# A skewed relative-position bias built on chip from shifted one-hot tables instead of through DRAM

### What does this kernel compute?

```python
def reference(x, mem, rel_bias, ...):
    h = rmsnorm(x, ln_mix[l])
    hq, hf, hi, hg, mq, mk, mv, ga, gb = jnp.split(h @ w_in[l], IN_OFFSETS, axis=-1)
    ya = hgrn2(hq, hf, hi, hg, lb_all[l], hg_norm[l])
    yb = moba(mq, mk, mv, rel_bias)
    z = jax.nn.sigmoid(ga) * (ya @ w_up_a[l]) + jax.nn.sigmoid(gb) * (yb @ w_up_b[l])
    x = x + z @ w_out[l]
    x = x + cross_attn(...)
    x = x + peer(...)            # 32 expert rows gathered per partition
    return rmsnorm(x, ln_final)

# in moba, whose one block holds all 256 tokens:
s_own = q @ k.T * scale
s_own = s_own + bias_tab[:, t5_bucket(maximum(dist_own, 0))]   # dist = query - key
s_own = where(dist_own >= 0, s_own, -inf)
```

### What does the change do?

The table product is replaced. GpSimd spreads the 33 x 8 bias table into a zeroed tile in which, for each octet `a` of the 32 queries, only the columns of that octet are filled; PE multiplies it by the one-hot table shifted by 8 columns an octet and sums the four octets in a bank. What is left of the shift, 0 to 7 columns by the query's place in its octet, is made by three steps on GpSimd (4, 2 and 1 columns), each blending a tile with its shifted self by a per-partition bit. The DRAM tensors and their DMAs are gone.

```diff
-USES = [... ("bias", [7], "bias_read", 1), ...
+USES = [... ("bias", [7, 6], "bias_read", 2), ...
 @block.gpsimd
-            pool.wait_ge(S("bias_read"), 1)
-            nc.gpsimd.tensor_copy(many_rows, across(rows[0:MB_H, 0:ROW_OWN], OWN)).then_inc(S("rows_many"), 1)
-            pool.dma_start(past_rows.ap(), rows[0:MB_H, ROW_OWN:ROW]).then_inc(S("rows_out"), 16)
-            pool.wait_ge(S("rows_many"), 1)
-            pool.dma_start(own_rows.ap(), many_rows).then_inc(S("rows_out"), 16)
-            pool.wait_ge(S("rows_out"), 32)
-            for j in range(MB_J):
-                q = slice(j * OWN, (j + 1) * OWN)
-                per = OWN * ROW_OWN
-                skew = bass.AP(tensor=own_rows, offset=j * MB_G * per + OWN - 1, ap=[[ROW_OWN - 1, OWN], [per, MB_G], [1, OWN]])
-                pool.dma_start(e["bias"][q, :, 0:OWN], skew).then_inc(S("bias_here"), 16)
-                skew = bass.AP(tensor=past_rows, offset=j * MB_G * (ROW - ROW_OWN), ap=[[1, OWN], [ROW - ROW_OWN, MB_G], [1, PAST]])
-                pool.dma_start(e["bias"][q, :, OWN:], skew).then_inc(S("bias_here"), 16)
+            step(nc.gpsimd.memset(flat(octet_lhsT[0:BUCKETS + 1]), 0.0))
+            pool.wait_ge(S("bias_in_here"), 32)
+            heads = relb[0:BUCKETS + 1, :].rearrange("p (j g) -> p g j", g=MB_G)
+            for a in range(OWN // OCTET):
+                for g in range(MB_G):
+                    nc.gpsimd.tensor_copy(by_octet[0:BUCKETS + 1, g, a, :, a, :], over(heads[:, g], OCTET)).then_inc(S("octets_ready"), 1)
+            pool.wait_ge(S("pack_here"), 16)
+            pool.wait_ge(S("bias_read"), 2)
+            for b in range(FINE):
+                by = OCTET >> (b + 1)
+                left = by - 1
+                ...
+                nc.gpsimd.tensor_scalar(shifted[:, :, own], wide[:, :, own_by], is_clear, None, ALU.mult)
+                step(nc.gpsimd.tensor_scalar(shifted[:, :, past], wide[:, :, past_by], is_set, None, ALU.mult))
+                nc.gpsimd.tensor_scalar(wide[:, :, own], wide[:, :, own], is_set, None, ALU.mult)
+                step(nc.gpsimd.tensor_scalar(wide[:, :, past], wide[:, :, past], is_clear, None, ALU.mult))
+                ends = (e["bias"][:, :, 0:OWN], e["bias"][:, :, OWN:]) if b == FINE - 1 else (wide[:, :, own], wide[:, :, past])
+                nc.gpsimd.tensor_tensor(ends[0], wide[:, :, own], shifted[:, :, own], ALU.add)
+                last = nc.gpsimd.tensor_tensor(ends[1], wide[:, :, past], shifted[:, :, past], ALU.add)
+                ...
 @block.tensor
-            mm(ps[0:MB_H, 0:ROW], relb[0:BUCKETS + 1, :], onehot_sb[0:BUCKETS + 1, :], True, True).then_inc(S("bias_full"), 1)
+            pe.wait_ge(S("octets_ready"), MB_G * (OWN // OCTET))
+            octets = range(OWN // OCTET)
+            for g in range(MB_G):
+                for a in octets:
+                    at = OWN - OCTET * (a + 1)
+                    mm(ps[g][:, 0:OWN_W], octet_lhsT[0:BUCKETS + 1, g, a, :], onehot_sb[0:BUCKETS + 1, at:at + OWN_W], a == 0, a == octets[-1])
+                for a in octets:
+                    at = ROW_OWN + OCTET * a
+                    last = mm(ps[g][:, OWN_W:OWN_W + PAST_W], octet_lhsT[0:BUCKETS + 1, g, a, :], onehot_sb[0:BUCKETS + 1, at:at + PAST_W],
+                              a == 0, a == octets[-1])
+                last.then_inc(S("bias_full"), 1)
 @block.scalar
-            nc.scalar.activation(rows[0:MB_H, :], banks[BANKS_OF["bias"][0]][0:MB_H, 0:ROW], ACT.Copy).then_inc(S("bias_read"), 1)
+            for g in range(MB_G):
+                act.wait_ge(S("bias_full"), g + 1)
+                nc.scalar.activation(wide[:, g, :], banks[BANKS_OF["bias"][g]][:, 0:OWN_W + PAST_W], ACT.Copy).then_inc(S("bias_read"), 1)
 @block.vector
-            dve.wait_ge(S("bias_here"), 16 * 2 * MB_J)
+            dve.wait_ge(S("bias_ready"), 1)
```

More of the change, by code:

```diff
@@ L59 @@
 PIECES = sum(COUNT.values())
-PACK = [("gains", 4 * KD), ("hg_lower", 2 * HG_H), ("valid", TT), ("eps", 1), ("ident", P), ("key_no", PK)]
+OCTET = 8
+FINE = 3
+OWN_W = OWN + OCTET - 1
+PAST_W = PAST + OCTET - 1
+PACK = [("gains", 4 * KD), ("hg_lower", 2 * HG_H), ("valid", TT), ("eps", 1), ("ident", P), ("key_no", PK), ("place_bits", 2 * FINE)]
 PACK_AT = {}
@@ L69 @@
 FIRST_OF = [0, 1, 8, 16, 24]
-USES = [("same", [3], "same_read", 1), ("bias", [7], "bias_read", 1), ("hf", [1, 2], "hf_read", 2),
+USES = [("same", [3], "same_read", 1), ("bias", [7, 6], "bias_read", 2), ("hf", [1, 2], "hf_read", 2),
         ("ssx", [0], "ssx_read", 1), ("x_own", [4], "x_own_read", 1),
@@ L115, in build_layer @@
         relb = sb("relb", MB_H)
-        rows = sb("rows", ROW)
         sum_sq = sb("sum_sq", T)
@@ L181, in build_layer @@
         mem_junk = flat(memT)[:, 0:D]
-        many_rows = flat(memT)[0:MB_H, 0:OWN * ROW_OWN].rearrange("p (q m) -> p q m", q=OWN)
+        by_octet = flat(memT)[:, D:2 * D].rearrange("p (g a j b i) -> p g a j b i", g=MB_G, a=OWN // OCTET, j=MB_J, b=OWN // OCTET)
+        octet_lhsT = flat(memT)[:, D:2 * D].rearrange("p (g a q) -> p g a q", g=MB_G, a=OWN // OCTET)
+        wide = flat(memT)[:, 0:MB_G * (OWN_W + PAST_W)].rearrange("p (g c) -> p g c", g=MB_G)
+        shifted = flat(memT)[:, D:D + MB_G * (OWN_W + PAST_W)].rearrange("p (g c) -> p g c", g=MB_G)
         e["z"], e["zT"] = arena[:, k_at:k_at + T], arena[:, k_at + T:k_at + 2 * T].rearrange("p (k t) -> p k t", k=KD)
@@ L190, in build_layer @@
         valid_col, eps, ident, key_no = packed_view("valid"), packed_view("eps"), packed_view("ident"), packed_view("key_no")
+        place_bit = packed_view("place_bits", FINE)
         ln_few, hg_few, valid_few = few_sb[0:4, 0:T], few_sb[0:4, T:T + HG_D], few_sb[0:1, T + HG_D:]
         r0, minus_r0, r1, ss1, r2, ss2, r_o, ss_o, r_y, ss_y = (stat[:, 20 + i:21 + i] for i in range(10))
-        own_rows = nc.dram_tensor("own_rows", (MB_H, OWN, ROW_OWN), f32, kind="Internal")
-        past_rows = nc.dram_tensor("past_rows", (MB_H, ROW - ROW_OWN), f32, kind="Internal")
         banks = [ctx.enter_context(nc.psum_tensor(f"bank{i}", [P, 512], f32)) for i in range(8)]
@@ L209, in build_layer @@
             S(r)
-        for n in ["pack_here", "relb_neg", "bias_in_here", "few_here", "group_ready", "mask_ready", "rows_many", "rows_out", "bias_here", "near_here",
-                  "mem_here", "out_done", "ones_ready", "restart_ones", "pool_ready", "f_ready", "k_ready",
+        for n in ["pack_here", "relb_neg", "bias_in_here", "few_here", "group_ready", "mask_ready", "octets_ready", "pool_chain", "bias_ready", "near_here",
+                  "mem_here", "out_done", "ones_ready", "pool_ready", "f_ready", "k_ready",
                   "eidx_ready", *[f"last_v_here{i}" for i in range(LAST)], "bias_full", "xg_ready", "sum_sq_ready", "ssx_full", "S_full", "Q_ready",
@@ L257, in _, with step @@
         def _(pool):
+            steps = [0]
+            def step(ins):
+                steps[0] += 1
+                ins.then_inc(S("pool_chain"), 1)
+                pool.wait_ge(S("pool_chain"), steps[0])
             nc.gpsimd.memset(ones[:, :], 1.0).then_inc(S("ones_ready"), 1)
             nc.gpsimd.memset(relb[:, :], NEG).then_inc(S("relb_neg"), 1)
-            nc.gpsimd.memset(flat(e["restart"]), 1.0).then_inc(S("restart_ones"), 1)
-            pool.wait_ge(S("restart_ones"), 1)
+            step(nc.gpsimd.memset(flat(e["restart"]), 1.0))
@@ new lines, in _ @@
+            pool.wait_ge(S("bias_in_here"), 32)
[8 more added lines that the diff above has]
+                left = by - 1
+                own, past = slice(0, OWN + left), slice(OWN_W, OWN_W + PAST + left)
+                own_by, past_by = slice(by, by + OWN + left), slice(OWN_W + by, OWN_W + by + PAST + left)
+                is_set, is_clear = place_bit[:, 0, b:b + 1], place_bit[:, 1, b:b + 1]
+                nc.gpsimd.tensor_scalar(shifted[:, :, own], wide[:, :, own_by], is_clear, None, ALU.mult)
[5 more added lines that the diff above has]
+                last = nc.gpsimd.tensor_tensor(ends[1], wide[:, :, past], shifted[:, :, past], ALU.add)
+                if b < FINE - 1:
+                    step(last)
+                else:
+                    last.then_inc(S("bias_ready"), 1)
@@ L382, in _ @@
             mm(ps[:, 0:P], tokens[0:OWN, :], tokens[0:OWN, :], True, True).then_inc(S("same_full"), 1)
-            ps = open_banks("bias")[0]
+            ps = open_banks("bias")
             pe.wait_ge(S("bias_in_here"), 32)
-            mm(ps[0:MB_H, 0:ROW], relb[0:BUCKETS + 1, :], onehot_sb[0:BUCKETS + 1, :], True, True).then_inc(S("bias_full"), 1)
+            pe.wait_ge(S("octets_ready"), MB_G * (OWN // OCTET))
[9 more added lines that the diff above has]
+                last.then_inc(S("bias_full"), 1)
             pe.wait_ge(S("xg_ready"), 2)
@@ L595, in _ @@
                 nc.scalar.activation(xsq[:, 4 * i * T:4 * (i + 1) * T], flat(x_sb[:, 4 * i:4 * i + 4]), ACT.Square).then_inc(S("xsq_ready"), 1)
-            act.wait_ge(S("bias_full"), 1)
```

(9 more changed lines are left out.)

### What did one profiled run look like?

One profiled execution on the slowest core, in us unless ns is written; L12 is line 12 of the kernel. 1 busy time (PEld: TensorE's weight loads), 2 busy tenths in 40 slices (PEclk: granted clock), 3 DMA queues, 4 the chain that ended last, 5 costly groups with the idle time before them and its releaser, 6 DMA issues.

```text
span 294.3 us, 3899 instructions; the slowest of 8 cores (291.6 to 294.3 us)
## 1 busy us (share of the span) xinstructions
PE 190.0 (65%) x1616; PEld 101.1 (34%) x1616; DVE 114.4 (39%) x275; ACT 41.9 (14%) x111; POOL 45.3 (15%) x55
## 2 busy tenths in 40 slices
PE   2399999399999986667788849360175342433244
PEld 0288887254474453202574317120010000000001
DVE  0900689125043042000210105719895545445362
ACT  2300313001028021011001102010210000000003
POOL 2432010000000000000000001771077325300000
PEclk9999999758999999755768855655555555555555
DMA  7999999999999999999999999999999999999950
GB/s 185 309 333 308 351 323 345 333 335 347 335 345 325 350 335 341 334 334 341 340 335 334 329 361 296 324 321 351 334 344 344 339 345 345 343 337 345 304 201 23
DMA packets 14165, 94.21 MB, mean 320 GB/s; under 512 B 1775, under 2 KB 2168, under 8 KB 3268
## 3 DMA queue, kind: packets, MB, share of 16 engines
q1 hardware_dynamic: 8784, 60.00, 60.8%
q0 software_dynamic: 5216, 33.89, 34.1%
q10 hardware_dynamic: 148, 0.08, 0.1%
HBM read 93.76 MB, written 0.20 MB: 319 GB/s over the span
## 4 chain that ended last, share of the span: by engine, by line
DMA 58%; PE 25%; DVE 6%; SPq 6%; issue 3%; ACT 1%; POOL 1%; DVEq 0%
DMA ring<-in_weights 24%; DMA ring<-in_experts,arena 22%; PE bank L316 20%; DMA ring<-in_subkeys 12%; SPq L246 5%; PE bank L566 1%; DVE arena L948 1%; SPq L249 1%; POOL ring L283 1%; DVE arena L877 1%; PE bank L420 1%; PE bank L509 1%; PE bank L468 1%; DVE arena L874 1%; ACT arena L607 0%
## 5 line engine op out<-in xcount | busy, mean ns | idle before, releaser
L316 PE MATMUL bank<-ring,arena 128*32 128x256 f32 (+3 forms) x704 | 71.6, 431 | 13.7 <-DMA ring<-in_weights 9.5
L566 PE MATMUL bank<-ring,arena 128*32 128x256 f32 x256 | 34.4, 634 | 57.0 <-DVE arena L942 57.0
L283 POOL DMA_INDIRECT ring<-in_experts,arena x34 | 35.4, 1041 | 176.7 <-DVE arena L895 137.7
L948 DVE SCALAR_TENSOR_TENSOR arena<-ring,arena 128x1024 f32<-128x1024 f32 x32 | 39.2, 1226 | 33.1 <-DMA ring<-in_experts,arena 32.9
L316 PEld LDWEIGHTS bank<-ring,arena 128*32 128x32 f32 (+1 forms) x704 | 33.7, 130 | 47.0 <-issue 25.1
L566 PEld LDWEIGHTS bank<-ring,arena 128*32 128x32 f32 x256 | 6.5, 141 | 84.7 <-DVE arena L942 84.7
L316 PE MATMUL bank<-arena,ring 128*128 128x256 f32 x128 | 31.0, 408 | 5.2 <-DMA ring<-in_weights 5.2
L316 PEld LDWEIGHTS bank<-arena,ring 128*128 128x128 f32 x128 | 26.2, 206 | 10.4 <-issue 6.3
L316 PE MATMUL bank<-ring,xg 128*32 128x256 f32 x192 | 16.5, 486 | 11.3 <-DMA ring<-in_weights 11.1
L713 ACT ACTIVATE arena<-arena 128x1 f32<-128x1 f32 x32 | 6.5, 203 | 70.9 <-DVE arena L948 70.9
L316 PEld LDWEIGHTS bank<-ring,xg 128*32 128x32 f32 x192 | 6.0, 127 | 19.7 <-DMA ring<-in_weights 15.3
(11 more groups left out here) (178 smaller groups left out, 153.9 us busy)
## 6 DMA issues: line engine op xcount, KB each, us to landing
ring<-in_weights SPq DMA_DIRECT2D x54, 1024.0 KB, 33.0
x_sb<-in_xT SPq DMA_DIRECT2D x2, 512.0 KB, 6.3
mem_sb<-in_mem SPq DMA_DIRECT2D x1, 1024.0 KB, 37.1
ring<-in_subkeys SPq DMA_DIRECT2D x2, 512.0 KB, 33.9
ring<-in_experts,arena POOLq DMA_INDIRECT x34, 30.0
arena<-past_rows POOLq DMA_DIRECT2D x4, 56.0 KB, 7.6
out<-arena SPq DMA_DIRECT2D x1, 128.0 KB, 1.7
pack<-in_packed SPq DMA_DIRECT2D x1, 93.5 KB, 2.2
```

The lines of the kernel that those rows point to most:

```text
L283: pool.indirect_dma_start(dst, None, table, bass.IndirectOffsetOnAxis(ap=index.bitcast(u32), axis=0)).then_inc(here, 16)
L316: return nc.tensor.matmul(o, lhsT, rhs, start=start, stop=stop)
L566: last = nc.tensor.matmul(y[j * OWN:(j + 1) * OWN, 0:T].rearrange("p (b c) -> p b c", c=P), l["cd"][:, n % 4, :], v[:, j], start=False, st ...
L948: STT(out=l["junk"], in0=ring[:, slot(n), 0:D], scalar=1.0, in1=l["H"], op0=ALU.mult, op1=ALU.mult, accum_out=l["dots"][:, n:n + 1]).then_ ...
```

### What were the times without the change?

| what | value |
|---|---|
| time, median of 3 runs | 295.86 us (295.49 to 297.02) |
| the profiled execution's own time, and the span of its slowest core | 297.2 us, 294.3 us |
| spans of the 8 cores | 291.6 to 294.3 us |
| moved by DMA, mean rate | 94.21 MB, 320 GB/s |
| DMA packets, of them under 512 B | 14165, 1775 |
| busy PE, PEld, DVE, ACT, POOL | 190.0, 101.1, 114.4, 41.9, 45.3 us |
| chain that ended last, share by engine | DMA 58%, PE 25%, DVE 6%, SPq 6%, issue 3% |
| busy share of the DMA engines, 40 slices, in tenths | 7999999999999999999999999999999999999950 |

### What happened to the run time?

Faster: a run takes 1.0% less time than it did.

| what | before | after |
|---|---|---|
| time, median of 6 runs each | 296.44 us (295.49 to 298.28) | 293.42 us (292.64 to 293.88) |
| ratio, 95% interval | | 0.9896 (0.9876 to 0.9917) |
| the profiled execution's own time, and the span of its slowest core | 297.2 us, 294.3 us | 293.88 us, 292.0 us |
| mean span of the 8 cores in it | 293.4 us | 290.2 us |
| bytes, packets | 94.21 MB, 14165 | 93.89 MB, 13846 |

The changed kernel is faster by 1.04%, 3.1 us (2.5 to 3.7). The span, the busy times and the lines that follow are those of core 0, its slowest; the rows of before were taken on core 4, the slowest there.

What follows compares the result with a forecast made beforehand. The DMA engines were taken to bound the kernel. Removing the round trip was to save 1.0 us for its bytes and 0.3 us for its short pieces, a sum of -1.3 us, giving 294.6 us, range 293.2 to 296.0.

Steps and rivals of the forecast that it cites:

- Bound by DMA, other engines only eat a backlog: Whole kernel: DMA engines nearly always busy; other engines' work moves the end only if it uses up the queued weights' backlog.
- The size of the round trip: Ten bias transfers to DRAM and back: 1.0 us for 0.335 MB at 320 GB/s, plus 0.3 us, together -1.3 us.
- its short packets: Round trip's transfers made of short pieces: 0.3 us counted beyond the 1.0 us for their bytes.
- a deficit: Slices 2 to 4, 7 to 29 us: 317 GB/s against 338 later; 0.47 MB, 1.4 us if all the round trip's.
- The bias is not waited for: VectorE reads the bias only after the score products, at 64 us; its shorter latency brings nothing.
- The added work was cheap: Kernel start: PE products 3.7 us, ending near 10.5 us; two ScalarE evictions about 0.45 us; GpSimd shift steps 5 to 7 us.
- The stated way to a slower end: GpSimd copies near 1 us each, first projection some 5 us late, part survives the backlog: 297.4 us; slower had 0.08.
- within 0.5%: Whole kernel's time within 0.5% of the kernel before: chance 0.50.
- faster by over 0.5%: Whole kernel's time more than 0.5% below the kernel before: chance 0.42.

### Why was the prediction right in its kind and too small in size?

**What made the kernel faster** is the DMA engines' time of the ten small transfers that carried the bias to DRAM and back. DMA bounds the kernel almost from start to end: a stream of 94 MB keeps the 16 engines near 100% busy. The packets of the round trip held them for 1.87 us each, and without them the weight stream is 1.7 us ahead from 30 us on and stays ahead. It was tested in both directions. With the round trip put back into the changed kernel, all gain was gone (ratio to the kernel before 0.9997, 0.9976 to 1.0019). With the round trip merely left out of the kernel before, one fill of the bias with zeros in its place, the ratio was 0.9921 (0.9897 to 0.9944). The spans of the eight cores, averaged over all runs, shrank by 2.4 us (2.1 to 2.6) then and by 2.5 us (2.1 to 2.9) with the whole change.

**Bound by DMA, other engines only eat a backlog: right.** The prediction held that only DMA time reaches the end, since weights are queued some 30 us ahead. The changed kernel's PE starts its first projection 5.5 us later, and the kernel ends sooner. With the added products made twice it starts 16 us later, at 28 us, and the time was 292.91 us beside 293.57 us of the changed kernel. The queue paid for it: the median weight piece took 33.0 us from issue to landing in the kernel before, 25 to 28 us in the changed kernel and 17 to 19 us with the products made twice (the last two on one chip, as medians of the single cores; another trace of the changed kernel has 21 to 32 us).

**The size of the round trip: the term that was mis-sized.** The prediction took 1.0 us for 0.335 MB at the mean rate and 0.3 us for its short packets, 1.3 us in all, though it saw a deficit that would have allowed 2.4. It gave most of that deficit, in 7 to 29 us, to the start of the kernel; but the rate from 22 to 29 us rose from 308 to 337 GB/s once the transfers were gone. The DMA records give 1.87 us: 128 reads of 512 and 3,584 B alone took 1.59 us an engine, 0.12 and 0.28 us a packet of the one and the other kind (0.47 x 16 / 64 and 1.12 x 16 / 64); a packet of 8 KB took 0.39 us. So what the packets took beyond their bytes was near 0.9 us, not 0.3. It is no fixed price of a short packet: the median packet of 512 B took 0.027 us, and a slow tenth of 0.43 us and more raised the mean. Why some are slow is not shown. Three round trips added to the changed kernel after 52 us cost 5.4 us in mean span against the kernel without any, 1.8 us each, and their packets took 1.4 us each, so a trip costs there too, though less than the early one. A load of 48 packets of 8 KB at the early place cost about 2 us in place of the 1.15 us that the usual duration of such packets gives.

**From 1.3 to 3.1 us.** The measured gain was 3.1 us (2.5 to 3.7), in a second measurement 2.6 us (1.6 to 3.5), and 2.3 us (1.7 to 3.0) with the round trip alone left out. The mean spans of the cores narrow it to 2.5 us (2.1 to 2.9) for the change and 2.4 us (2.1 to 2.6) for the round trip alone, in a kernel where PE idles near 52 us as before. So the round trip explains the whole gain of that size, and nothing is left that PE would have to explain. Some 1.9 us of it is shown by the packets' durations and 1.7 us by the stream at 30 us. The trace of the kernel before seems to allow more, with a lead of 2.2 to 2.3 us from 58 MB on; but it is of an execution at 297.2 us, above its median, in which the packets of 4 KB and more that both kernels move took 276.7 us an engine against 276.1 in the changed kernel. Against the trace with the round trip put back, which has the transfers and the new work on PE, the changed kernel's lead is 1.3 to 1.8 us. Why the kernel gains some 0.5 us more than the packets took stays open, and so does the rest up to the 3.1 us of the first measurement, which may be scatter.

**The bias is not waited for: right, but it did not come earlier.** The prediction held that a shorter latency of the bias would bring nothing. The bias lay ready at 34 us and was read at 61 us, when the score products were done. In the kernel before it had landed by 31.7 to 33.7 us, so its latency was not shorter at all; the shift steps, put at an end near 19 us, ended at 34 us.

**The added work was cheap: wrong on PE and GpSimd, without consequence.** PE's sixteen products were priced at 3.7 us, to end at 10.5 us, before the first weights; they took 9.8 us and ended at 17.57 us. The price per column came from the steady stretch of a later projection. Here PE ran at half the pace of that stretch, which accounts for most of the miss, and the products of 39 columns took longer than their columns (both below). The eight copies took 2.25 us. The shift steps were put at 5 to 7 us and took 16.1 us (18.27 to 34.33).

**The stated way to a slower end happened and cost nothing.** The prediction's rival was a first projection 5 us late through slow copies, with 297.4 us. The lateness came (17.57 us instead of 12.11), but chiefly through the products; the copies moved their start by 2.1 us, from 5.65 to 7.73 us. It went first into PE's idle time near 52 us: PE was busy for 4.06 of the 10 us from 50 us on in the kernel before and for all 10 in the changed one. What was left went into the 33 us by which weights are issued ahead of their landing. With the round trip put back beside all the new work, the kernel took what the kernel before took.

**The odds.** 294.6 us was forecast with the range 293.2 to 296.0, and "within 0.5%" as the likeliest; the time was 293.42 us, 1.04% below, and "faster by over 0.5%" had been given 0.42. The mis-sized term alone moved it over that border. That the time still lies inside the range, 0.2 us from its lower end, is in part luck: the forecast was subtracted from 295.86 us of three runs, and six runs gave 296.44 us, so it missed the gain by 1.8 us and the time by 1.2.

### What carries over to other kernels?

In a kernel whose DMA engines are busy throughout, price a transfer by the summed duration of its packets over 16 engines, at their durations in the trace, not by its bytes over the mean rate: here 0.33 MB took 1.9 us and not 1.0. Take that as a floor: the kernel gained about 2.4 us, and 48 added long packets, priced at 1.15 us, cost about 2. That a small round trip's latency is hidden says nothing of its cost, and what replaces it on idle engines can be several times dearer than planned and still be free, as long as the loads are issued further ahead than it delays them: here 16 us of lateness were free with 33 us of queue. Test it from both sides: take the transfers out alone, and put them back alone.

### What did the runs show of the hardware?

**PE began at half rate, and the granted clock of the profile does not show it.** Of the changed kernel, PE alone in two windows of its first projection (us, busy time, instructions, granted clock, DMA share, GB/s):

```profile
17.70:22.30 4.60, 4.60 (x11) 1.00 1.03 338
23.30:33.30 10.00, 10.00 (x48) 1.00 0.98 336
```

Eleven passes of 256 columns in 4.6 us are 0.42 us each, and 48 in 10 us are 0.21 us each (the counts rounded by the windows' edges). The same two paces stand on both sides of a recorded step of the clock later in that trace, where passes of this shape start 0.427 us apart at the granted clock 0.50 (1.2 GHz) and 0.216 us apart at 1.00 (2.4 GHz):

```profile
137.90:138.90 1.00, 1.00 (x4) 0.50 1.03 336
139.30:141.40 2.10, 2.10 (x11) 1.00 1.05 335
```

The clock column says 1.00 in both early windows, because the first clock record of that core is at 22.9 us; ahead of it nothing is recorded. In the kernel before the same step was at 17.9 us. Work put at the very start of a kernel is priced from rows at the start.

**Narrow products are not priced by their columns.** At this pace a pass of 231 columns took 0.385 us, from start to start, and one of 39 columns 0.213 us. The Trainium skill, page "TensorE: Matmul & The Clock Gate", section "LDWEIGHTS (loading the stationary operand)", says that a weight load takes its time by the columns of the stationary operand, whatever its rows. The trace agrees: all these products load 128 columns, and their weight loads, with only 33 rows filled, took 330 ns in the mean, those of the first projection with 128 rows, at the same pace of PE, 333 ns. That the weight load is what holds a pass of 39 columns to 0.213 us is an inference; no run varied it.

**GpSimd multiplies by a value per partition at a third of the rate of a constant.** With the factor from a column of `pack`, 454 elements took 1.42 us, 3.1 ns an element; with constants, 1,024 elements took 1.05 us (L305), 1.0 ns an element; that is one size, and another place in memory. Adding two tiles took 1.15 us for 454 elements and 0.33 us for 70, 2.1 ns for each further element. For that last one the Trainium skill, page "GPSIMD Engine Reference", section "3.1 Elementwise — side-by-side cycle accounting", gives about 2.6 cycles an element, 2.2 ns at 1.2 GHz, as an estimate from the page; the trace agrees.
